# Expert weights of a mixture-of-experts step: one 2 MB transfer each in place of two 1 MB halves

### What is the reference?

```python
D_MODEL, N_EXPERTS, D_FF_EXPERT = 1024, 16, 512

def moe(h, router_w, router_bias, w_gate, w_up, w_down):
    ...
    gates = (jax.nn.one_hot(idx, N_EXPERTS, dtype=F32) * w[..., None]).sum(1)
    y = jnp.zeros(t.shape, F32)
    for e in range(N_EXPERTS):
        he = jax.nn.silu(t @ w_gate[e]) * (t @ w_up[e])
        y = y + gates[:, e:e + 1] * (he @ w_down[e])

for layer in range(DEPTH):          # DEPTH = 2
    ...
    x = layer_norm(ALPHA * x + mix, ln1_w[layer], ln1_b[layer])
    ff = moe(x, router_w, router_bias, w_gate[layer], w_up[layer], w_down[layer])
    x = layer_norm(ALPHA * x + ff, ln2_w[layer], ln2_b[layer])
```

### What was edited?

The expert matrices are loaded by `fill`, in one transfer of 2 MB each. `HALVED` is now true for the very first weight alone. `half_ready` then waits for the whole slot at either half, so that the second wait for a matrix is always met. TensorE still reports after each half, but a refill now waits for the count of the second half. `last_reader` and the order of the matrices are as they were.

```diff
-        HALVED = [n == 0 or MOE0 <= n < C_IN0 or n >= MOE1 for n in range(len(PLACE))]
+        HALVED = [n == 0 for n in range(len(PLACE))]
...
                 for pair in range(PAIRS):
                     views = [expert_views(layer, bass.ds(2 * pair + j, 1)) for j in range(2)]
                     for i in range(3):
-                        for half in range(2):
-                            for j in range(2):
-                                fill_half(n0 + 6 * pair + 2 * i + j, half, views[j][i])
+                        for j in range(2):
+                            fill(n0 + 6 * pair + 2 * i + j, views[j][i])
...
         def half_ready(eng, n, half):
-            eng.wait_ge(sem(f"{FILLED[half]}{PLACE[n]}"), 16 * (NTH[n] if half else NTH_HALF[n]))
+            if HALVED[n]:
+                eng.wait_ge(sem(f"{FILLED[half]}{PLACE[n]}"), 16 * (NTH[n] if half else NTH_HALF[n]))
+            else:
+                eng.wait_ge(sem(f"slot_filled{PLACE[n]}"), 16 * NTH[n])
```

### Where does the old version spend its time?

How to read it: one execution, slowest core, us unless ns; L and a number is a source line. 1 busy time by engine, 2 the same in 40 slices (tenths; PEclk the granted TensorE clock), 3 DMA queues, 4 the chain that set the end, 5 groups by cost and what they waited for, 6 DMA issues and landing times.

```text
span 1021.7 us, 12645 instructions
## 1 busy us (share of the span) xinstructions
PE 971.2 (95%) x4959; PEld 626.4 (61%) x4959; DVE 377.8 (37%) x931; ACT 273.4 (27%) x589; POOL 100.3 (10%) x167
## 2 busy tenths in 40 slices
PE   8989999889997999999998899999989999999996
PEld 6767777667876454544535787777866354545434
DVE  2457786844015121211114336665134021212114
ACT  3534434122014100000002247887132100100002
POOL 2321223251000000000000000113100000000000
PEclk9999999999999999999999999999999999999999
DMA  9943535966832899999999534442782999999991
GB/s 381 349 170 130 190 151 190 372 256 243 344 112 94 362 422 413 420 421 421 421 421 427 211 133 151 168 153 88 310 348 91 424 413 422 422 420 421 421 380 44
DMA packets 38990, 299.63 MB, mean 293 GB/s; under 512 B 4808, under 2 KB 6344, under 8 KB 8456
## 3 DMA queue, kind: packets, MB, share of 16 engines
q1 hardware_dynamic: 33696, 268.52, 64.7%
q0 software_dynamic: 4544, 29.65, 7.8%
q10 hardware_dynamic: 688, 0.60, 0.2%
HBM read 283.32 MB, written 15.53 MB: 292 GB/s over the span
## 4 chain that ended last, share of the span: by engine, by line
PE 78%; DMA 9%; DVE 7%; ACT 3%; issue 2%; POOL 0%; ACTq 0%; DVEq 0%; POOLq 0%
PE bank L1193 20%; PE bank L1217 10%; PE bank L1353 7%; PE bank L839 7%; PE bank L1086 6%; PE bank L1228 5%; PE bank L1178 5%; DMA ring<-in_w_up 4%; PE bank L1340 4%; PE bank L1107 2%; PE bank L1121 2%; PE bank L1115 1%; DMA spread<-v_rows 1%; DMA W<-in_conv_cols 1%; DMA spread<-xd_rows 1%
## 5 line engine op out<-in xcount | busy, mean ns | idle before, releaser
L1193 PE MATMUL bank<-ring,A 128*64 128x512 f32 x880 | 223.0, 592 | 2.4 <-issue 1.7
L839 PE MATMUL bank<-xT,ring 128*128 128x264 f32 x704 | 165.4, 391 | 4.0 <-ACT A L1438 2.6
L839 PEld LDWEIGHTS bank<-xT,ring 128*128 128x128 f32 x704 | 132.2, 191 | 34.3 <-issue 10.7
L1193 PEld LDWEIGHTS bank<-ring,A 128*64 128x64 f32 x880 | 73.8, 137 | 124.1 <-issue 124.1
L1217 PE MATMUL bank<-ring,W 128*64 128x512 f32 x448 | 113.4, 595 | 0.9 <-ACT W L1671 0.9
L2241 DVE TENSOR_TENSOR W<-W,bank 128x512 f32<-128x512 f32 x16 | 11.0, 687 | 204.5 <-PE bank L1193 204.5
L1353 PE MATMUL bank<-xT,ring 128*128 128x264 f32 x320 | 78.9, 395 | 0.0
L1217 PEld LDWEIGHTS bank<-ring,W 128*64 128x64 f32 x448 | 34.9, 137 | 60.9 <-issue 59.8
L1353 PEld LDWEIGHTS bank<-xT,ring 128*128 128x128 f32 x320 | 58.8, 192 | 11.4 <-issue 1.8
L764 POOL TENSOR_SCALAR xT<-xT,vecs 128x264 f32<-128x264 f32 x4 | 5.6, 1399 | 604.3 <-DVE xT L2095 604.3
L1193 PE MATMUL bank<-A 128*64 128x512 f32 x144 | 63.5, 592 | 0.8 <-DMA ring<-in_w_up 0.8
(11 more groups left out here) (313 smaller groups left out, 1142.7 us busy)
## 6 DMA issues: line engine op xcount, KB each, us to landing
ring<-in_w_gate SPq DMA_DIRECT2D x56, 1024.0 KB, 13.8
ring<-in_w_down SPq DMA_DIRECT2D x56, 1024.0 KB, 13.7
ring<-in_w_up SPq DMA_DIRECT2D x54, 1024.0 KB, 16.9
ring<-in_w_ab SPq DMA_DIRECT2D x10, 2048.0 KB, 8.5
ring<-in_w_c SPq DMA_DIRECT2D x8, 2048.0 KB, 13.9
A<-in_w_up SPq DMA_DIRECT2D x10, 1024.0 KB, 14.0
ring<-in_w_oab SPq DMA_DIRECT2D x4, 2048.0 KB, 11.0
A<-in_w_gate SPq DMA_DIRECT2D x8, 1024.0 KB, 13.1
```

What stands on the lines that cost most here:

```text
L839: mm = pe.matmul(ab_bank(m)[:, 0:T], slot(AB_IN0 + m // 4, 8)[:, c, (m % 4) * P:(m % 4 + 1) * P], xT[:, c, :], start=(c == 0), stop=(c == ...
L1193: mm = pe.matmul(bank[i][64 * j:64 * j + 64, :], xg[:, 2 * (pair % 2) + j, c, :], slot(n0 + 6 * pair + 2 * i + j, 8)[:, c, :], start=(c == ...
```

### How fast was the old version?

| | before |
|---|---|
| median of 3 runs | 1019.91 us (1019.34 to 1023.15) |
| the profiled execution: its time, its span | 1023.78 us, 1021.7 us |
| TensorE matmul busy, share of the span | 971.2 us, 95% |
| VectorE, ScalarE, GpSimd busy | 377.8, 273.4, 100.3 us |
| moved by DMA | 299.63 MB, mean 293 GB/s |
| mean granted clock of TensorE | 0.985 of full speed |
| expert stage of layer 0, of layer 1 (first to last expert matmul) | 330.3 to 550.1 us, 781.1 to 1001.0 us |

### What was expected?

It took TensorE's reading of prefetched weights, then the 421 GB/s weight stream, as the kernel's limits in turn. Late start 6.9, late refill 2, less 3 for higher rate, made about 6 us: 1026 us, range 1019 to 1031.

### What happened to the run time?

Run time went up by 0.66%.

The changed kernel takes 1026.62 us (median of 5 runs, 1024.92 to 1028.06) against 1019.91 us before: the ratio is 1.0066, with a 95% interval of 1.0043 to 1.009, so it is slower by 6.7 us.

What follows compares the result with a forecast made beforehand.

Steps and rivals of the forecast that it cites:

- The late start: At each layer's last "up", all 32 matmuls of a weight pair stand behind the landing, not half: 3.4 us, twice 6.9 us.
- The late refill of slots: When the stream resumes, first refill 3.4 us later, less 1 MB already there (2.5 us): net 1 us a layer, 2 us.
- The higher rate of whole transfers: In each layer's roughly 195 us of saturated stream, a third of 2.4% (431 against 421 GB/s) comes back: 3 us.
- The sag of TensorE's clock: A longer wait of TensorE could let its clock sag and add a little; no figure given.
- That "down" lands in time behind the last "up": At the end of each layer, the "down" weights land in time behind the last "up"; no cost given.
- That the queue of issued transfers covers the later releases of slots in the middle of a stage: In the middle of an expert stage the queue covers later slot releases; no cost given.
- The strongest way to a result without loss: In the saturated stream the full 2.4% carries over, giving 4.6 us a layer back and ending at 1019.7 us.
- The forecast's second figure for this way: With the full 2.4% carried over and the late refill costing nothing either, the kernel ends at 1017 us.

### Why the forecast of a loss held, and where its sum was off

The main cause of the 6.7 us is that TensorE, at the last "up" pair of each layer, can't begin before both whole matrices have landed. The landing of the last "up" weights sets the time in both kernels, before and after. Behind it stood 16 matmuls (3.65 us) and stand now 32 (7.09 us in layer 0, 8.52 us in layer 1 with part of them at a lower clock). With only that pair of each layer put back in halves the kernel took 1021.3 us in place of 1026.6; with the old transfers and only the late start added to the kernel before it took 1029.7 in place of 1020.1.

The three effects can be sized from stage lengths, from the first to the last expert matmul, both layers added: 439.75 us in the kernel before. The column "slow matmuls" is what the 32 matmuls behind the landing took beyond 7.09 us each time; it is taken off, since it comes and goes. Each row is one profiled execution:

| kernel, against the kernel before | longer by | slow matmuls | left |
|---|---|---|---|
| late start alone (halves sent and refilled as before) | 8.8 us | 1.7 | 7.1 us |
| late start and late refill, each matrix as two 1 MB transfers one behind the other | 12.3 us | 3.4 | 8.9 us |
| the change: late start and late refill, with whole 2 MB transfers | 5.9 us | 1.4 | 4.5 us |

With the late start alone, which leaves the transfers as they were, the landing lay 0.5 us later in one layer and 0.3 us earlier in the other than before. So a difference of two rows is good to about 1 us at best, by this estimate. The median times of the three kernels are 9.6, 8.6 and 6.7 us above before: they don't separate the first two rows, and between the last two they show 1.9 us where the stages show 4.4 us without the slow matmuls.

- The late start was forecast at 6.9 us for both layers, half the matmuls of the last "up" pair each time. It measured 7.1 us. That step held.
- The late refill of slots was forecast at 2 us: the stream resumes 3.4 us later, less 1 MB that is already there. The difference of the second and first rows (in which the order of the halves changed too) is 8.9 - 7.1 = 1.8 us, though unevenly, 0.2 us in layer 0 and 1.6 in layer 1. The bytes moved bear out the working: in the first 20 us of the two stages the kernel with late refill and 1 MB transfers moved 240 and 239 GB/s, against 313 and 310 GB/s with the late start alone, some 1.4 MB less a layer. Less the 1 MB that was already there this is 0.4 MB, or 1 us a layer at 421 GB/s. That step held, as far as one execution of each can tell.
- The higher rate of whole transfers was forecast to give back 3 us, a third of the 2.4% between 431 GB/s early in the kernel and 421 in the expert stage. This was the term that was mis-sized: 427 GB/s were reached, 1.4% more, and the difference of the second and third rows is 8.9 - 4.5 = 4.4 us. By the forecast's own working 1.4% of 195 us would be 5.5 us for both layers. With the same matrices sent as 1 MB transfers one behind the other, the rate was 421 again. The rest of the 2.4% was not a matter of the transfer size: the early stretch kept its 431 GB/s with the change, and the expert stage stayed at 427.
- The sag of TensorE's clock was named but left out of the sum as "a little". In the one profiled execution of the changed kernel it cost 8.52 - 7.09 = 1.4 us. It made up for the undersized gain: 7.1 + 1.8 - 4.4 + 1.4 = 5.9 us, where the forecast had 6. So the total of 1026 was close partly by luck, as two errors of 1.4 us cancelled.
- That "down" lands in time behind the last "up" held in the changed kernel, as its chain shows. It held only because the late "up" gave it time: once "up" of the last pair went in halves, the wait moved to "down", 1.5 us in layer 0 and 1.2 us in layer 1.
- That the queue of issued transfers covers the later releases of slots in the middle of a stage held nearly: in layer 0 TensorE waited 0.6 us for one earlier "up" (3 waits, 5.7 us in all, less 2.55 us at the last "up" of each layer), and as it still had to wait at the last "up", this didn't move the end of the stage.
- The strongest way to a result without loss was the full gain in rate, 2.4%. 1.4% came, and the 4.4 us that it gave are less than the 7.1 us of the late start. The forecast's second figure for this way, without a cost of the late refill, is 2 us below 1019.7 and so 1017.7, not 1017; it lies below the range, which began at 1019.

The Trainium skill's page "Perfetto Trace Analysis", section "DMA Optimizations", says that larger transfers use the bandwidth better, and that splitting them may let work start sooner when the DMA engines are generally idle. The trace agrees with the first half: 427 against 421 GB/s. On the second it goes further: here the engines were full (share 1.01), and splitting the last pair still brought TensorE's start forward.

### What carries over to other kernels?

When a stream of weights is the limit, the grain of a transfer (how much must land before the consumer may start) costs where the consumer has just caught up. Here that was one place, the last pair of each layer. Look in the chain for the transfer whose landing sets the time, and count the work that stands behind it; here that work, not the number of waits removed, was the price of a larger grain. Large transfers for the bulk and small ones for the last pair made the stage shorter than either form alone (219.0 us, against 219.9 with all halves and 222.8 with all whole, the mean of two stages of one execution each). No gain over the kernel before showed in the time (1021.16 against 1020.31 us). Look at the next transfer too, since the wait moved on to it when only "up" was halved, and weigh a gain of 1 us a stage against a spread of about 5 us between runs.

### What did the runs show of the hardware?

- Two sizes of large transfers differed in rate, with DMA full in both. From 870 to 960 us the large packets were of 8 KB with 1 MB transfers and of 16 KB with 2 MB ones, by the queue's lines below (packets, MB, share), first before, then after; about a ninth of the packets in each are under 512 bytes. Transfer size and packet size changed together, so which of them makes the 1.4% stays open.

```profile
DMA packets 5195, 37.88 MB, mean 421 GB/s; under 512 B 575, under 2 KB 575, under 8 KB 575
```

```profile
DMA packets 2633, 38.41 MB, mean 427 GB/s; under 512 B 289, under 2 KB 289, under 8 KB 289
```

- A wait of TensorE of one and the same length is sometimes followed by a lower clock and sometimes not. With the change it waited 2.55 us for the last "up" in both layers: the 32 matmuls behind it took 7.09 us in layer 0 and 8.52 us in layer 1, where the granted clock was 0.83 on average from 980 to 990 us, so part of that stretch ran at 1.2 GHz and the rest at 2.4. With only the late start added to the kernel before it waited 2.84 us in layer 0, with 8.78 us behind it, and 2.85 us in layer 1, with 7.09 us. With the change made but in 1 MB transfers it waited 2.87 and 2.81 us, with 8.78 us behind both. That is four of six, in one execution of each kernel. The Trainium skill's page "TensorE: Matmul & The Clock Gate", section "HAM oscillation — how this bites in real kernels", tells of a kernel whose waits for transfers, longer than these, made it start cold every time. Here it was four waits of six, at 1.4 to 1.7 us each. What decides it was not tried.
